# Seven half-wide block products in place of eight in part of the up projections

### What is the reference?

```python
def conv_glu_ffn(h, w_up, w_conv, b_conv, w_down):
    a, u = jnp.split(h @ w_up, 2, axis=-1)
    return (jax.nn.gelu(dwconv3(a, w_conv, b_conv)) * u) @ w_down

def conv_ffn(xn, w_up, conv_w, w_down):
    up = xn @ w_up
    a, g = jnp.split(up, 2, axis=-1)
    a = causal_dwconv(a, conv_w)
    return (jax.nn.silu(a) * g) @ w_down
```

### What does the change do?

Pairs 0 and 1 of each up projection stay as they were, and so do pairs 3, 5, ... 15 and 16 to 21. The seven pairs 2, 4, ... 14 are computed by a seven-product scheme for two-by-two block matrices. The pair's weights are taken as two-by-two blocks (two units by two halves of the 1024 input features), `x` likewise (two halves of the features by two halves of the tokens). Seven products of 256 columns, each over four blocks of 128 features, take the place of eight. Four of them use differences of blocks of `x`, made once per up projection during the first two pairs (`XG`, `XD`, `TH`, `TL`). Four sums or differences of weight quarters are made for each such pair on VectorE (`weight_sums`) in the pair's own `RAW` slots, and are split into high and low parts like the others; three of them and one more quarter borrow the slots of the following pair. VectorE puts the seven products together (`pair_first`, `pair_second`). The first sixteen pairs are no longer a hardware loop but unrolled, with the engines' order of work changed as shown.

```diff
+PAIR0 = 2
+NWINO = 7
+HM = S // 2
+HK = KB // 2
+TAIL0 = (PAIR0 + 2 * NWINO) // 2
...
+    XG = at("XG", 56, [P, KB, S])
+    XD = at("XD", 72, [P, 4, HK, HM])
+    TL = at("TL", 72, [P, 4, HK, HM], F32R)
+    TH = at("TH", 28, [P, 4, HK, HM], F32R)
+    FIRST, RUN = SQ[:, 0:HM], SQ[:, HM:S]
...
+    WP = {1: bank[2][:, 0:HM], 2: bank[3][:, 0:HM], 5: bank[4][:, 0:HM], 4: bank[5][:, 0:HM],
+          6: bank[6][:, 0:HM], 3: bank[2][:, HM:S], 7: bank[3][:, HM:S]}
...
+    def up_slots(name):
+
+        return [(U[name] + n) % NSLOT for n in range(NSLOT)]
+
+    def quarter(t, s, h):
+
+        return t[:, s, h * UW // 2:(h + 1) * UW // 2]
...
+        def low_quarter(s, h, s_raw, h_raw):
+
+            for c in range(2):
+                w = slice(h * UW // 2 + c * 2 * P, h * UW // 2 + (c + 1) * 2 * P)
+                r = slice(h_raw * UW // 2 + c * 2 * P, h_raw * UW // 2 + (c + 1) * 2 * P)
+                last = nc.gpsimd.tensor_tensor(WL[:, s, w], RAW[:, s_raw, r], WH[:, s, w].bitcast(F32), ALU.subtract)
+            return last
+
+        def up_lows(name, l):
+
+            for j in range(2 * PAIR0):
+                lo(U[name], j, 0, 0)
+            s0, s1, s2, s3 = up_slots(name)
+            for i in range(NWINO):
+                w = NWINO * l + i
+                u = U[name] + 2 * (PAIR0 + 2 * i)
+                pool.wait_ge(w_hi, 5 * w + 1)
+                low_quarter(s1, 0, s1, 1).then_inc(w_lo, 1)
+                pool.wait_ge(w_hi, 5 * w + 2)
+                low_quarter(s0, 0, s0, 0).then_inc(w_lo, 1)
+                pool.wait_ge(w_hi, 5 * w + 3)
+                low_quarter(s0, 1, s0, 1).then_inc(w_lo, 1)
+                pool.wait_ge(w_hi, 5 * w + 4)
+                low_quarter(s1, 1, s1, 1).then_inc(w_lo, 1)
+                pool.wait_ge(w_hi, 5 * w + 5)
+                low_quarter(s2, 1, s0, 0).then_inc(w_lo, 1)
+                pool.wait_ge(half_hi, 2 * w + 1)
+                low_quarter(s2, 0, s2, 0)
+                pool.wait_ge(hi_ready, u + 1)
+                low_quarter(s3, 0, s0, 1).then_inc(lo_ready, 1)
+                pool.wait_ge(hi_ready, u + 2)
+                low_quarter(s3, 1, s1, 0).then_inc(lo_ready, 1)
+                pool.wait_ge(hi_ready, u + 3)
+                low_quarter(s2, 1, s2, 1).then_inc(lo_ready, 1)
+                pool.wait_ge(half_hi, 2 * w + 2)
+                low_quarter(s3, 0, s3, 0)
+                pool.wait_ge(hi_ready, u + 4)
+                low_quarter(s3, 1, s3, 1).then_inc(lo_ready, 1)
+            los(name, 11, 4, TAIL0)
...
-        def up(name, l, iters, fn):
-            with act.Fori(0, iters) as i:
+        def up(name, l, gain, fn):
+
+            def part(i, n):
+                act.wait_ge(conv_ready, i * 2 + (FB * l + n + 1))
+                A_(TD[:], TC[:], fn).then_inc(glu_ready, 1)
+
+            def high(i, n):
+                act.wait_ge(ff_ready, i * 2 + (FB * l + n + 1))
+                A_(blk(FH, i * 2 + n), TA[:], ACT.Copy).then_inc(ffh_ready, 1)
+
+            def diff_hi(c, t):
+
+                act.wait_ge(x_diff, 4 * l + c + 1)
+                A_(TH[:, t, :, :], XD[:, t, :, :], ACT.Copy).then_inc(xd_hi, 1)
+
+            def whole(u):
+
+                hi(u, 0, 0, 0)
+
+            def hi_quarter(s, h, s_raw, h_raw):
+
+                return A_(quarter(WH, s, h), quarter(RAW, s_raw, h_raw), ACT.Copy)
+
+            u0 = U[name]
+            whole(u0 + 3)
+            for k in range(KB):
+                A_(XG[:, k, :], X[:, k, :], ACT.Identity, scale=col(gain, k)).then_inc(xg_ready, 1)
+            part(0, 0)
+            diff_hi(0, 0)
+            diff_hi(1, 2)
+            high(0, 0)
+            diff_hi(2, 1)
+            diff_hi(3, 3)
+            s0, s1, s2, s3 = up_slots(name)
+            for i in range(NWINO):
+                w = NWINO * l + i
+                m = PAIR0 + 2 * i
+                u = u0 + 2 * m
+                act.wait_ge(unit_done, u - 2)
+                act.wait_ge(raw_full[s1], 16 * ((u + 1) // NSLOT + 1))
+                hi_quarter(s1, 0, s1, 1).then_inc(w_hi, 1)
+                act.wait_ge(raw_full[s0], 16 * (u // NSLOT + 1))
+                hi_quarter(s0, 0, s0, 0).then_inc(w_hi, 1)
+                hi_quarter(s0, 1, s0, 1).then_inc(w_hi, 1)
+                if i:
+                    high(0, m - 2)
+                act.wait_ge(w_sum, 4 * w + 1)
+                hi_quarter(s1, 1, s1, 1).then_inc(w_hi, 1)
+                act.wait_ge(w_sum, 4 * w + 3)
+                act.wait_ge(unit_done, u - 1)
+                hi_quarter(s2, 1, s0, 0).then_inc(w_hi, 1)
+                part(0, m - 1)
+                act.wait_ge(raw_full[s2], 16 * ((u + 2) // NSLOT + 1))
+                hi_quarter(s2, 0, s2, 0).then_inc(half_hi, 1)
+                act.wait_ge(w_sum, 4 * w + 4)
+                act.wait_ge(unit_done, u)
+                hi_quarter(s3, 0, s0, 1).then_inc(hi_ready, 1)
+                hi_quarter(s3, 1, s1, 0).then_inc(hi_ready, 1)
+                high(0, m - 1)
+                act.wait_ge(w_prod, 3 * w + 1)
+                A_(FIRST, WP[1], ACT.Copy).then_inc(w_copy, 1)
+                act.wait_ge(w_prod, 3 * w + 3)
+                hi_quarter(s2, 1, s2, 1).then_inc(hi_ready, 1)
+                act.wait_ge(raw_full[s3], 16 * ((u + 3) // NSLOT + 1))
+                act.wait_ge(unit_done, u + 1)
+                hi_quarter(s3, 0, s3, 0).then_inc(half_hi, 1)
+                act.wait_ge(unit_done, u + 2)
+                hi_quarter(s3, 1, s3, 1).then_inc(hi_ready, 1)
+                part(0, m)
+            m = 2 * TAIL0 - 1
+            whole(u0 + 2 * m + 2)
+            high(0, m - 1)
+            whole(u0 + 2 * m + 3)
+            part(0, m)
+            whole(u0 + 2 * m + 4)
+            high(0, m)
+            with act.Fori(TAIL0, 11) as i:
                 for n in range(2):
-                    hi(U[name], 2 * n + AHEAD, i, 4)
-                    act.wait_ge(conv_ready, i * 2 + (FB * l + n + 1))
-                    A_(TD[:], TC[:], fn).then_inc(glu_ready, 1)
-                    hi(U[name], 2 * n + 1 + AHEAD, i, 4)
-                    act.wait_ge(ff_ready, i * 2 + (FB * l + n + 1))
-                    A_(blk(FH, i * 2 + n), TA[:], ACT.Copy).then_inc(ffh_ready, 1)
+                    hi(u0, 2 * n + AHEAD, i, 4)
+                    part(i, n)
+                    hi(u0, 2 * n + 1 + AHEAD, i, 4)
+                    high(i, n)
...
-        def up(name, l, iters, off, taps, bias):
-            with dve.Fori(0, iters) as i:
+        def up(name, l, off, taps, bias):
+
+            banks = LB[O[name] % 2], LB[(O[name] + 1) % 2]
+
+            def first_out(i, n):
+
+                dve.wait_ge(unit_done, i * 4 + (U[name] + 2 * n + 1))
+                v.tensor_tensor(TA[:], banks[0][:], R[:], ALU.mult).then_inc(lin_free, 1)
+                dve.drain()
+                conv3(TA, taps, i * 2 + n, bias, off).then_inc(conv_ready, 1)
+
+            def glu(i, n):
+
+                dve.wait_ge(glu_ready, i * 2 + (FB * l + n + 1))
+                v.tensor_tensor(TA[:], TE[:], TD[:], ALU.mult).then_inc(ff_ready, 1)
+                dve.wait_ge(ffh_ready, i * 2 + (FB * l + n + 1))
+                v.tensor_tensor(blk(FL, i * 2 + n), TA[:], blk(FH, i * 2 + n).bitcast(F32), ALU.subtract)\
+                    .then_inc(ffl_ready, 1)
+                dve.drain()
+
+            def second_out(i, n):
+
+                dve.wait_ge(unit_done, i * 4 + (U[name] + 2 * n + 2))
+                v.tensor_tensor(TE[:], banks[1][:], R[:], ALU.mult).then_inc(lin_free, 1)
+                dve.drain()
+                glu(i, n)
+
+            def diff(t, a, b):
+
+                v.tensor_tensor(XD[:, t, :, :], a, b, ALU.subtract).then_inc(x_diff, 1)
+
+            def diff_lo(c, t):
+
+                dve.wait_ge(xd_hi, 4 * l + c + 1)
+                v.tensor_tensor(TL[:, t, :, :], XD[:, t, :, :], TH[:, t, :, :].bitcast(F32), ALU.subtract)\
+                    .then_inc(xd_lo, 1)
+
+            b11, b12 = XG[:, 0:HK, 0:HM], XG[:, 0:HK, HM:S]
+            b21, b22 = XG[:, HK:KB, 0:HM], XG[:, HK:KB, HM:S]
+            first_out(0, 0)
+            dve.wait_ge(xg_ready, KB * l + HK)
+            diff(0, b12, b11)
+            dve.wait_ge(xg_ready, KB * l + KB)
+            diff(2, b22, b12)
+            second_out(0, 0)
+            diff(1, b22, XD[:, 0, :, :])
+            dve.drain()
+            diff(3, b21, XD[:, 1, :, :])
+            diff_lo(0, 0)
+            diff_lo(1, 2)
+            diff_lo(2, 1)
+            diff_lo(3, 3)
+            s0, s1, _, _ = up_slots(name)
+            a11, a12 = quarter(RAW, s0, 0), quarter(RAW, s0, 1)
+            a21, a22 = quarter(RAW, s1, 0), quarter(RAW, s1, 1)
+
+            def weight_sums(w):
+
+                dve.wait_ge(w_lo, 5 * w + 1)
+                v.tensor_tensor(a22, a21, a22, ALU.add).then_inc(w_sum, 1)
+                dve.wait_ge(w_lo, 5 * w + 2)
+                dve.drain()
```

(150 more changed lines are left out.)

### Where does the old version spend its time?

How to read it: one execution, slowest core, us unless ns; L and a number is a source line. 1 busy time by engine, 2 the same in 40 slices (tenths; PEclk the granted TensorE clock), 3 DMA queues, 4 the chain that set the end, 5 groups by cost and what they waited for, 6 DMA issues and landing times.

```text
span 2098.1 us, 29633 instructions
## 1 busy us (share of the span) xinstructions
PE 2090.3 (100%) x9860; PEld 1709.4 (81%) x9860; DVE 972.7 (46%) x1682; ACT 884.3 (42%) x1355; POOL 1164.5 (56%) x1554
## 2 busy tenths in 40 slices
PE   9999999999999999999999999999999999999999
PEld 7788888888888888888888888888777778888887
DVE  6567564334455551234445544213377755545300
ACT  5544556223434343332244344224466655434321
POOL 8553346556555556555455656565544536556653
PEclk9999999999999999999999999999999999999999
DMA  6333222323332333323233333333322213333332
GB/s 234 119 99 114 63 64 70 106 78 123 92 100 93 96 94 102 95 91 100 91 101 100 96 94 89 108 94 101 111 81 81 81 61 101 100 100 90 103 92 76
DMA packets 62667, 203.70 MB, mean 97 GB/s; under 512 B 7056, under 2 KB 8720, under 8 KB 62576
## 3 DMA queue, kind: packets, MB, share of 16 engines
q1 hardware_dynamic: 60624, 201.54, 30.9%
q10 hardware_dynamic: 1952, 0.99, 0.2%
HBM read 199.42 MB, written 2.26 MB: 96 GB/s over the span
## 4 chain that ended last, share of the span: by engine, by line
PE 98%; DVE 1%; DMA 0%; DVEq 0%; ACT 0%; issue 0%; ACTq 0%; SPq 0%
PE bank L1652 28%; PE bank L1654 28%; PE bank L1653 28%; PE bank L1992 1%; PE bank L2018 1%; PE bank L1761 1%; PE bank L2004 1%; PE bank L1706 1%; PE bank L1965 1%; PE bank L1967 1%; PE bank L1966 1%; PE bank L1891 1%; PE bank L1889 1%; PE bank L1890 1%; PE bank L2049 1%; PE bank L1802 1%
## 5 line engine op out<-in xcount | busy, mean ns | idle before, releaser
L519 POOL TENSOR_TENSOR WL<-RAW,WH 128x256 fp32r<-128x256 f32 x1424 | 1105.8, 809 | 865.7 <-ACT WH L655 858.8
L1652 PE MATMUL bank<-XH,WH 128*128 128x512 f32 x1688 | 661.2, 392 | 0.3 <-DVE FG L1571 0.3
L1654 PE MATMUL bank<-XH,WL 128*128 128x512 f32 x1688 | 657.2, 389 | 0.0
L1653 PE MATMUL bank<-XL,WH 128*128 128x512 f32 x1688 | 656.9, 389 | 0.0
L655 ACT ACTIVATE WH<-RAW 128x1024 fp32r<-128x1024 f32 (+1 forms) x366 | 372.9, 1023 | 236.1 <-PE bank L1654 208.4
L1652 PEld LDWEIGHTS bank<-XH,WH 128*128 128x128 f32 x1688 | 316.9, 188 | 68.4 <-issue 2.8
L1654 PEld LDWEIGHTS bank<-XH,WL 128*128 128x128 f32 x1688 | 316.9, 188 | 66.7
L1653 PEld LDWEIGHTS bank<-XL,WH 128*128 128x128 f32 x1688 | 317.0, 188 | 64.5
L1652 PE MATMUL bank<-FH,WH 128*128 128x512 f32 x528 | 205.4, 389 | 0.0
L1653 PE MATMUL bank<-FL,WH 128*128 128x512 f32 x528 | 205.4, 389 | 0.0
L1654 PE MATMUL bank<-FH,WL 128*128 128x512 f32 x528 | 205.4, 389 | 0.0
(11 more groups left out here) (336 smaller groups left out, 2618.5 us busy)
## 6 DMA issues: line engine op xcount, KB each, us to landing
RAW<-in_w_up SPq DMA_DIRECT2D x132, 512.0 KB, 3.5
RAW<-in_w_att SPq DMA_DIRECT2D x50, 512.0 KB, 3.6
RAW<-in_w_down SPq DMA_DIRECT2D x48, 448.0 KB, 3.2
RAW<-in_w_down SPq DMA_DIRECT2D x24, 512.0 KB, 3.5
RAW<-in_w_ain SPq DMA_DIRECT2D x24, 512.0 KB, 3.4
RAW<-in_w_fa SPq DMA_DIRECT2D x24, 512.0 KB, 3.6
RAW<-in_w_mrg SPq DMA_DIRECT2D x15, 512.0 KB, 3.9
RAW<-in_w_mrg SPq DMA_DIRECT2D x24, 256.0 KB, 2.7
```

What stands on the lines that cost most here:

```text
L519: last = nc.gpsimd.tensor_tensor(WL[:, s, w], RAW[:, s, w], WH[:, s, w].bitcast(F32), ALU.subtract)
L1652: mm(dst[:, 0:width], WH[:, s, w], a, start=start and k == 0, stop=False)
L1653: mm(dst[:, 0:width], WH[:, s, w], b, start=False, stop=False)
L1654: last = mm(dst[:, 0:width], WL[:, s, w], a, start=False, stop=stop and k == kc - 1)
```

### How long did it take before?

| | |
|---|---|
| median of 3 runs | 2099.42 us (2099.3 to 2099.99) |
| profiled execution, its span (it has no other time of its own) | 2098.1 us |
| TensorE busy | 2090.3 us (100%) |
| VectorE busy | 972.7 us (46%) |
| ScalarE busy | 884.3 us (42%) |
| GpSimd busy | 1164.5 us (56%) |
| TensorE's share of the chain that ended last | 98% |
| granted TensorE clock, all 40 slices | 9 tenths or more |

### What was expected?

TensorE was taken to bound the up projections before, VectorE's in-order work after the change; 12 us over six intervals plus 12 us at the start, in three projections, made 72 us, hence 2170 us (range 2115 to 2215 us).

### What happened to the run time?

Run time went up by 3.8%.

The changed kernel takes 2178.83 us (2177.63 to 2181.29), against 2099.36 us for the kernel before in the same rounds: a ratio of 1.038, 95% interval 1.0365 to 1.0394, that is 79.5 us slower. The profiled execution has a span of 2176.2 us, 78.1 us over the one before.

What follows compares the result with a forecast made beforehand.

Steps and rivals of the forecast that it cites:

- VectorE's round: VectorE's in-order work per two pairs of an up projection: about 23.7 us against 21.76 us; six intervals lose 12 us.
- TensorE's saving: In the up projections, half-wide matmuls take 10.08 us per changed pair against 10.88 us; 16.8 us saved over 21 pairs.
- The start of each projection: VectorE's eight instructions on 1024 columns delay the first weight sums; first changed pair ends 12 us later, in each projection.
- The other side: VectorE's work fits beside TensorE's and the start is hidden; only 16.8 us saved remain, 2083 us; chance of faster 0.14.

### Why was the prediction right, and where its steps were off?

The forecast was 2170 us, slower, and the kernel took 2178.83 us against 2099.36 us.

**The main cause.** VectorE works through its instructions in order, and with the weight sums and the recombination of the seven products it needs 24.1 us for every two pairs of an up projection, one changed and one not (24.30 us as a mean, with the rounds in which TensorE's clock fell). TensorE needs only 20.98 us for them, 0.78 us less than before, but its sixth product of a changed pair depends on a weight quarter that ScalarE issues behind an activation, which waits for a convolution on VectorE; so VectorE's round sets the pace, and TensorE stands idle 70.8 us in all. Of VectorE's 24.1 us, 4.4 us are there only because GpSimd is busy beside it (told below). Taking work from VectorE showed it: with its four weight sums left out, and with them ScalarE's waits for them, a changed pair ended every 20.98 us instead of every 24.30 us, and the kernel took 2109.9 us. GpSimd had all of its work in that run and was busy 20.32 us of a 21.00 us window, so its load did not set the pace. Keeping TensorE at work in its waits, with a granted clock of 1.000 throughout, left the interval at 24.14 us and the time at 2174.5 us, and moving ScalarE's activation behind the weight quarters left it at 23.47 us and 2158.3 us.

**TensorE's saving: right.** The forecast took 0.120 us for a half-wide matmul and 16.8 us over 21 changed pairs. In the changed kernel the half-wide matmuls start 0.12 us apart while the clock is full, and where no other engine held TensorE up, two pairs took 20.98 us against 21.76 us.

**VectorE's round: right in size partly by luck, wrong in its parts.** The forecast put 23.7 us on it: 18 us busy, 4 us for some 26 gaps of 0.17 us, and 1.7 us for two round trips to ScalarE. Measured were 24.1 us, but 19.45 us busy, some 1.3 us in all for the gaps (about 0.08 us each; an instruction of 0.69 us starts 0.78 us before the next one in the unrolled code), 2.1 us for the two round trips, and 1.1 us or more of waiting for the sixth product, which the forecast did not have. Errors cancelled each other: the gaps were less than half as long, and the instructions longer than the rows of the kernel before had them. Those that add, subtract or multiply two operands in SBUF took up to 1.05 to 1.15 us for 512 columns, and 0.69 us where GpSimd had little to do: with GpSimd's low quarters cut to 16 columns each, VectorE's 25 instructions took 15.06 us instead of 19.45 us, the interval was 20.98 us, and the kernel took 2101.4 us. So the change pushed up GpSimd's load and VectorE's load at the same time, and each made the other slower: in a stretch in which the weight sums run, GpSimd's instructions took 1187 ns, against 809 ns as a mean of the kernel before.

GpSimd's instructions in that stretch (592.4 to 596.9 us) of the changed kernel:

```profile
L578 POOL TENSOR_TENSOR WL<-RAW,WH 128x256 fp32r<-128x256 f32 x5 | 5.8, 1187 | 0.0
```

The Trainium skill, "SBUF — State Buffer", section "Who interferes with whom", states that a VectorE instruction with two SBUF inputs contends with a GpSimd instruction that reads SBUF. The trace agrees: 1.05 us beside GpSimd and 0.69 us without, while the instructions with one operand in PSUM stayed at 0.68 and 0.42 us. One more instruction grew that is not of this kind: the first step of a convolution, which reads one tile and a column of constants, took 0.81 to 0.88 us against 0.55 us.

**The start of each projection: right in size, wrong in its source.** The forecast gave 12 us to each start and put them in the main on VectorE's eight instructions on differences of x, which stand ahead of the first weight sums, with a convolution, an activation and two low quarters behind them. The start did cost 10.4 us. But with the sums and the differences both nearly left out, the first changed pair still ended 5.9 us late, and the kernel gained 10.9 us in all by leaving out the differences, not the 25 us expected of it. The step that failed is that it looked on VectorE alone for what holds up the first weight quarters: on ScalarE they also stand behind eight copies of x and four high differences, and GpSimd stands idle until they come and then has ten instructions to do at once. Its row in the changed kernel:

```profile
563.67 11.30 POOL L578 TENSOR_TENSOR WL<-RAW,WH 128x256 fp32r<-128x256 f32 x10 [9.70 <-ACT WH L963]
```

With GpSimd's low quarters cut to 16 columns, and VectorE's instructions on the differences in place, the first changed pair ended 5.3 us sooner, so about half of the start's cost goes with GpSimd's work. How the rest divides between VectorE and ScalarE was not settled.

**The whole.** Three starts of 10.4 us and eighteen intervals with 2.54 us too much, as read in the first projection, make 77 us, where 72 us had been forecast and 79.5 us were measured. The other side, 2083 us with only TensorE's saving left, was not reached even where the intervals came down to 20.98 us: with the start still slow, the kernel took 2101.4 us and 2109.9 us, no gain on 2099.4 us.

**The lower clock.** The forecast did not have it. After some of its waits TensorE's matmuls start 0.21 us apart instead of 0.12 us, at a granted clock of 0.5, the lower of its two levels (1.2 GHz for 2.4). About 185 matmuls start in these stretches, each some 0.09 us late, which is an estimated 17 us. Most of that is hidden: a late product shortens the next wait, which VectorE's round ends anyway. With matmuls that nobody reads put into the waits, the clock stayed up and the time fell by 4.3 us only.

### What carries over to other kernels?

Fewer columns through TensorE pay only if every engine that feeds it can work in the shorter time: add up the busy time of each in-order engine over one round, with the round trips in it, and compare that with the new TensorE time, not with the old one. When a change adds work with two SBUF operands to VectorE and elementwise work to GpSimd at the same time, price both by rows in which they run beside each other (here 1.05 us instead of 0.69 us, and 1.19 us instead of a mean of 0.81 us). The engine that a profile names at the end of a wait is only the last link: here GpSimd ended all of the 24 waits, and leaving out VectorE's four sums removed 21 of them.

### What did the runs show of the hardware that was not expected?

- A VectorE instruction with two SBUF operands does not become cheap by becoming short when GpSimd is busy: with 16 columns it took 0.54 to 0.61 us, with 512 columns 1.05 us. Beside an idle GpSimd it took 0.17 and 0.69 us, so the addition was about 0.4 us at either length.
- VectorE and GpSimd fall into step: during the weight sums, VectorE's instructions started every 1.15 us. That is more than either needs (0.69 us with GpSimd nearly idle, and 0.74 us as the median of GpSimd's low quarters in the kernel before) and less than both together (1.43 us).
- In unrolled code dependent VectorE instructions followed each other after about 0.08 us, where the loop of the kernel before had some 0.17 us or more between them.
- TensorE's clock went down to its lower level around an idle stretch of 2.89 us in one round (a granted clock of 0.51 from 604.5 to 607.9 us) and stayed up through one of 2.60 us in the next (1.00 from 628.3 to 631.8 us); filled with matmuls that nobody reads, the same waits left it at 1.000.
